# Expert weights in a ring of eight slots, two output buffers, gathers that do not wait for stores, and squares of two norms taken early

## What was changed

The weight ring has eight places: the six slots, one place in the region `spare` of the arena that the old block buffers held, and one made of `dead` and `apart`. Every matrix is read in chunks of 512 columns, and the fetches run eight ahead. The outputs of units alternate between two buffers, each with its own semaphore for its store; ScalarE waits for the store of two units back. GpSimd's loop runs in pairs of units: gather when the rows are turned, then store when the copy is there, with no wait for a store; an odd count gives one unit more of gather and store without matmuls. In norms 1 and 4 each tile is squared when it is updated, GpSimd adds the first seven, and TensorE sums that total and the eighth tile; the first half of the prompt columns is scaled ahead of the samples.

```diff
@@ -200,6 +200,9 @@
         hblk = [c2(D) for _ in range(2)]
         hbT = [c2(DT, P) for _ in range(2)]
         ysb = [c2(D) for _ in range(2)]
+        rows, hbt, *yout = (arena[:, i * 512:(i + 1) * 512] for i in range(4))
+        hbt = hbt.rearrange("p (j n) -> p j n", j=4)
+        spare = arena[:, 4 * 512:4 * 512 + 4096]
         sg = c2(FE)
         sgs_at = c2.at
...
@@ -336,6 +343,36 @@
         def state_rows(dram, h, t):
             return dram[0, :, h, t * P:(t + 1) * P, :].rearrange("b p v -> p b v")
+        RING = 8
+        def place_of(l, k):
+            n = k % RING
+            if n in (4, 5):
+                return "spare" if n == 5 else "dead"
+            return (L[l]["base"] + (n if n < 4 else n - 2)) % 6
+        def parts_of(l, k):
+            at = place_of(l, k)
+            if at == "dead":
+                return ((dead[:, 0:3072], 0), (apart.rearrange("p a b -> p (a b)")[:, 0:1024], 3072))
+            return ((spare if at == "spare" else W[:, at, :], 0),)
+        def chunk(l, k, i):
+            for part, first in parts_of(l, k):
+                if 0 <= i * 512 - first < part.shape[1]:
+                    return part[:, i * 512 - first:i * 512 - first + 512]
+        def landing(l, k):
+            at = place_of(l, k)
+            if isinstance(at, str):
+                n, each = 6 * l + k // RING + 1, 32 if at == "dead" else 16
+                return side_in[at], n * each
+            return slot_in[at], L[l]["counts"][at] + 16 * (k // RING + 1)
         def h_tile(t, i):
             return hT[:, t, i // 2, (i % 2) * P:(i % 2) * P + P] if i < 4 else hS[:, t, :]
...
@@ -476,6 +517,16 @@
             def norm_sum(k):
                 g = claim(("ss", k), "act")
+                if k in (1, 4):
+                    seven, eighth = (squares_at(k)[:, t, :, :] for t in (0, DT - 1))
+                    pe.wait_ge(seven_summed, k // 3 + 1)
+                    for a in range(2):
+                        mm(g[:, a, 0:HALF], ones, seven[:, a, :], True, False)
+                    pe.wait_ge(sq_ready, (k - (k > 3)) * DT + DT)
+                    for a in range(2):
+                        last = mm(g[:, a, 0:HALF], ones, eighth[:, a, :], False, True)
+                    last.then_inc(group_done, 1)
+                    return
                 for t in range(DT):
                     pe.wait_ge(sq_ready, (k - (k > 3)) * DT + t + 1)
                     for a in range(2):
@@ -486,7 +537,8 @@
             def wait_h(k):
-                pe.wait_ge(hs_ready, k + 1)
+                if k not in (1, 4):
+                    pe.wait_ge(hs_ready, k + 1)
                 h_seen[:] = [k, 0]
...
@@ -750,34 +803,30 @@
                 def unit(e, b):
-                    wg, wu, wd = (W[:, (base + 3 * e + j) % 6, :].rearrange("p (t n) -> p t n", n=(FE, FE, D)[j])
-                                  for j in range(3))
-                    slots = [(base + 3 * e + j) % 6 for j in range(3)]
-                    landed_at = [slot_count[i] + 16 * ((3 * e + j) // 6 + 1) for j, i in enumerate(slots)]
-                    w_in = [slot_in[i] for i in slots]
-                    pe.wait_ge(w_in[0], landed_at[0])
+                    w_in = [landing(l, 3 * e + j) for j in range(3)]
+                    pe.wait_ge(*w_in[0])
                     pe.wait_ge(s["hb_ready"], b + 1)
-                    project_chunk(psG, wg, 0).then_inc(s["gate_done"], 1)
-                    pe.wait_ge(w_in[1], landed_at[1])
-                    project_chunk(psU, wu, 0).then_inc(s["up_done"], 1)
+                    project_chunk(psG, 3 * e, 0).then_inc(s["gate_done"], 1)
+                    pe.wait_ge(*w_in[1])
+                    project_chunk(psU, 3 * e + 1, 0).then_inc(s["up_done"], 1)
                     pe.wait_ge(s["sg_ready"], b * 2 + 1)
-                    project_chunk(psG, wg, 1).then_inc(s["gate_done"], 1)
+                    project_chunk(psG, 3 * e, 1).then_inc(s["gate_done"], 1)
                     pe.wait_ge(s["hid_ready"], b * 2 + 1)
                     turn_hid(0)
-                    project_chunk(psU, wu, 1).then_inc(s["up_done"], 1)
+                    project_chunk(psU, 3 * e + 1, 1).then_inc(s["up_done"], 1)
                     pe.wait_ge(s["gathered"], b * 16 + 32)
                     turn_rows()
                     pe.wait_ge(s["hid_ready"], b * 2 + 2)
                     pe.wait_ge(s["hidT_ready"], b * 2 + 1)
                     turn_hid(1)
-                    pe.wait_ge(w_in[2], landed_at[2])
+                    pe.wait_ge(*w_in[2])
                     pe.wait_ge(s["yout_ready"], b + 1)
                     for c in range(2):
                         pe.wait_ge(s["hidT_ready"], b * 2 + (c + 1))
                         for h in range(2):
                             for d in range(2):
                                 last = mm(psY[UNIT * d:UNIT * d + UNIT, :],
-                                          hidT[:, c, h * UNIT:h * UNIT + UNIT], wd[:, 2 * h + c, d * 512:(d + 1) * 512],
+                                          hidT[:, c, h * UNIT:h * UNIT + UNIT], chunk(l, 3 * e + 2, 2 * (2 * h + c) + d),
                                           c == 0 and h == 0, c == 1 and h == 1)
                     last.then_inc(s["y_done"], 1)
@@ -793,8 +842,14 @@
                     if e in SHARED_AFTER:
                         shared_down(6)
                 for i in range(6):
-                    slot_count[i] += 16 * NE * 3 // 6
-                pe.wait_ge(s["yout_ready"], hi + 1)
+                    slot_count[i] += 16 * NE * 3 // RING
+                pe.wait_ge(s["y_done"], hi)
+                pe.sem_inc(s["gate_done"], 2)
+                pe.sem_inc(s["th_done"], 1)
+                pe.sem_inc(s["y_done"], 1)
+                pe.wait_ge(s["route_ready"], 2)
+                pairs = pe.value_load(units[0:1, NE:NE + 1], min_val=NE // 2, max_val=MAXUNIT // 2)
+                pe.wait_ge(s["yout_ready"], pairs * 2 + 1)
                 while shared_t[0] < DT:
                     shared_down()
...
@@ -1110,12 +1165,17 @@
             def norm(k, x_need, shift, same_x=False, between=None, out=hT):
                 if not same_x:
-                    act.wait_ge(x_updated, x_need)
+                    sq_at = squares_at(k) if k in (1, 4) else hT
                     for t in range(DT):
-                        act.activation(hT[:, t, :, :], xT[:, t, :, :], ACT.Square,
+                        act.wait_ge(x_updated, x_need - DT + t + 1 if k in (1, 4) else x_need)
+                        act.activation(sq_at[:, t, :, :], xT[:, t, :, :], ACT.Square,
                                        scale=D ** -0.5).then_inc(sq_ready, 1)
                     g = grp(("ss", k))
-                    act.activation(rs[:, :, :], xw(g), ACT.Sqrt, bias=cst("eps")).then_inc(freed, 1)
+                    for a in range(2):
+                        last = act.activation(rs[:, a, :], g[:, a, 0:HALF], ACT.Sqrt, bias=cst("eps"))
+                        if a == 0:
+                            last.then_inc(rms_ready, 1)
+                    last.then_inc(freed, 1)
                 if between is not None:
                     between()
                 if shift is not None:
...
@@ -1196,33 +1256,35 @@
                 def copy_rows(need):
                     act.wait_ge(s["th_done"], need)
-                    cp(hbT[0].rearrange("p t n -> p (t n)")[:, 0:4 * P], psT).then_inc(s["hb_ready"], 1)
-
-                def unit(b, first=False):
+                    cp(hbt.rearrange("p j n -> p (j n)"), psT).then_inc(s["hb_ready"], 1)
+                def unit(b, u, nth):
                     for c in range(2):
                         act.wait_ge(s["gate_done"], b * 2 + (c + 1))
                         act.activation(sg[:, c * P:(c + 1) * P], psG[:, c * P:(c + 1) * P], ACT.Silu).then_inc(s["sg_ready"], 1)
                     copy_rows(b + 2)
                     act.wait_ge(s["y_done"], b + 1)
-                    if not first:
-                        act.wait_ge(s["y_free"], b)
-                    cp(ysb[0][:, 0:512], psY).then_inc(s["yout_ready"], 1)
+                    if nth is not None:
+                        act.wait_ge(s["stored"][u], nth * 16)
+                    cp(yout[u], psY).then_inc(s["yout_ready"], 1)
                 act.sem_inc(s["yout_ready"], 1)
                 act.wait_ge(s["rows_out"][0], 48)
                 act.wait_ge(s["rows_out"][1], 32)
                 copy_rows(1)
-                unit(0, first=True)
-                act.wait_ge(s["route_ready"], 1)
-                total = act.value_load(units[0:1, NE - 1:NE], min_val=NE, max_val=MAXUNIT)
-                with act.Fori(1, total) as b:
-                    unit(b)
+                for u in range(2):
+                    unit(u, u, None)
+                act.wait_ge(s["route_ready"], 2)
+                pairs = act.value_load(units[0:1, NE:NE + 1], min_val=NE // 2, max_val=MAXUNIT // 2)
+                with act.Fori(1, pairs) as it:
...
```

(157 more changed lines are left out.)

## The program it belongs to

```python
def rmsnorm(x, g):
    return x * rsqrt(mean(x * x) + EPS) * g
...
        x = x + g1[:, None, :] * y
        h = modulate(rmsnorm(x, P['norm_ffn_g'][l]), sh2, sc2)
        x = x + g2[:, None, :] * moe_ffn(h, ...)
...
def moe_ffn(h, ...):      # per token: pick 1 of 4 groups, then the top 2 experts in it
    ...
    hid = silu(t @ w_gate[e]) * (t @ w_up[e]) * gates[e]     # 1024 -> 512
    routed = sum over e of hid @ w_down[e]                    # 512 -> 1024
    shared = (silu(t @ ws_gate) * (t @ ws_up)) @ ws_down
    return routed + shared
```

## Baseline

| what | before |
|---|---|
| median of 3 runs | 1798.76 us (1790.31 to 1802.14) |
| the profiled execution's own time | 1798.56 us |
| its span in the trace | 1797.0 us |
| PE (matmul) busy | 1611.2 us, 90% |
| VectorE, ScalarE, GpSimd busy | 466.0, 305.0, 191.9 us |
| moved by DMA | 383.40 MB, 213 GB/s over the span |
| chain that ended last | PE 50%, DMA 34%, VectorE 6%, issue 5% |
| largest lines of the chain | matmuls 47%, store `y_rows<-arena` 32% |

### One profiled run, no edit

One profiled execution on the slowest core, in us unless ns is written; L12 is line 12 of the kernel. 1 busy time (PEld: TensorE's weight loads), 2 busy tenths in 40 slices (PEclk: granted clock), 3 DMA queues, 4 the chain that ended last, 5 costly groups with the idle time before them and its releaser, 6 DMA issues.

```text
span 1797.0 us, 30729 instructions
## 1 busy us (share of the span) xinstructions
PE 1611.2 (90%) x12539; PEld 1191.9 (66%) x12539; DVE 466.0 (26%) x1212; ACT 305.0 (17%) x601; POOL 191.9 (11%) x289
## 2 busy tenths in 40 slices
PE   5999999999989899888857999989899898989876
PEld 4868768687668666666546766557787666666654
DVE  3224042250541000001025445451240000000015
ACT  3120110201140111111014223230130111111013
POOL 0100000000002111111020220000002111111120
PEclk9999999999999989999987999998989999999996
DMA  9956382664841968889952330107214868888942
GB/s 355 364 170 235 122 282 94 220 232 155 300 184 46 368 241 301 313 316 389 382 191 88 106 86 1 30 1 281 94 48 159 289 232 300 318 302 323 385 137 94
DMA packets 209333, 383.40 MB, mean 213 GB/s; under 512 B 30799, under 2 KB 77829, under 8 KB 209102
## 3 DMA queue, kind: packets, MB, share of 16 engines
q1 hardware_dynamic: 161300, 325.36, 49.9%
q0 software_dynamic: 35232, 39.76, 7.0%
q10 hardware_dynamic: 12698, 16.75, 2.7%
HBM read 348.83 MB, written 32.77 MB: 212 GB/s over the span
## 4 chain that ended last, share of the span: by engine, by line
PE 50%; DMA 34%; DVE 6%; issue 5%; POOL 2%; ACT 1%; POOLq 1%; DVEq 0%; SPq 0%; ACTq 0%
PE PS L413 47%; DMA y_rows<-arena 32%; POOL arena L1934 1%; DVE xT L1715 1%; DMA arena<-y_rows,didx 1%; PE PS L457 1%; DVE rs L1427 1%; DVE hT L1430 1%; PE PS L668 1%; PE PS L1012 1%; DVE wring L1788 1%; DMA arena<-x_sample 1%; DVE arena L1696 0%; POOL idxc L1930 0%; DVE arena L1874 0%
## 5 line engine op out<-in xcount | busy, mean ns | idle before, releaser
L413 PE MATMUL PS<-wring,arena 128*64 128x128 f32 (+4 forms) x7136 | 550.7, 317 | 23.1 <-ACT arena L1205 19.5
L413 PEld LDWEIGHTS PS<-wring,arena 128*64 128x64 f32 (+2 forms) x7136 | 389.6, 137 | 166.8 <-issue 128.9
L413 PE MATMUL PS<-hT,wring 128*128 128x260 f32 (+2 forms) x1696 | 371.7, 385 | 10.6 <-ACT hT L1125 9.9
L413 PEld LDWEIGHTS PS<-hT,wring 128*128 128x128 f32 (+1 forms) x1696 | 315.4, 191 | 63.9 <-issue 14.5
L1080 ACT ACTIVATE arena<-PS 128x512 f32<-128x512 f32 (+4 forms) x132 | 86.6, 658 | 756.9 <-PE PS L413 285.4
L1673 DVE TENSOR_TENSOR arena<-arena,PS 128x128 f32<-128x128 f32 x92 | 26.5, 288 | 381.2 <-PE PS L413 273.2
L413 PE MATMUL PS<-arena 128*128 128x128 f32 (+5 forms) x512 | 100.6, 397 | 2.2 <-DVE arena L1505 1.3
L413 PE MATMUL PS<-arena,wring 128*128 128x260 f32 (+1 forms) x448 | 95.4, 393 | 0.4 <-DVE arena L1756 0.4
L413 PEld LDWEIGHTS PS<-arena 128*128 128x128 f32 (+1 forms) x512 | 69.7, 199 | 36.4 <-issue 23.3
L413 PEld LDWEIGHTS PS<-arena,wring 128*128 128x128 f32 (+1 forms) x448 | 77.7, 186 | 16.8 <-issue 4.7
L735 PE MATMUL PS<-shape_tables_sb,arena 128*128 128x128 f32 x192 | 34.3, 305 | 56.1 <-DMA arena<-h_rows,idxc 54.1
(11 more groups left out here) (270 smaller groups left out, 1326.0 us busy)
## 6 DMA issues: line engine op xcount, KB each, us to landing
wring<-moe_w_gate SPq DMA_DIRECT2D x32, 2048.0 KB, 15.4
wring<-moe_w_up SPq DMA_DIRECT2D x32, 2048.0 KB, 19.3
wring<-moe_w_down SPq DMA_DIRECT2D x32, 2048.0 KB, 19.2
wring<-w_ada SPq DMA_DIRECT2D x24, 2048.0 KB, 14.0
wring<-ret_w_in SPq DMA_DIRECT2D x16, 1024.0 KB, 8.1
y_rows<-arena POOLq DMA_DIRECT2D x62, 256.0 KB, 12.2
wring<-state_ret SPq DMA_DIRECT2D x8, 1024.0 KB, 11.8
out_state_s<-wring ACTq DMA_DIRECT2D x8, 1024.0 KB, 11.0
```

The costliest lines, as they stand in the source:

```text
L413: return pe.matmul(out, lhsT=lhsT, rhs=rhs, start=start, stop=stop)
```

## On the chip

Run time went down by 5.5%.

The changed kernel takes 1696.91 us (median of 4 runs, 1694.62 to 1697.38) against 1795.35 us before (4 runs): a ratio of 0.9447 (95% interval 0.941 to 0.9484), or 98.4 us less.

What follows compares the result with a forecast made beforehand. It took the expert stages to be held by GpSimd's waits for stores, and by weights late in layer 0. Sum: 1798.8 - 50 (stages) - 11 (norms) - 2 (prompt scaling) = 1736 us, range 1712 to 1766 us.

Steps and rivals of the forecast that it cites:

- The term for the expert stages: Both expert stages: PE stands idle 81 us in all, of which 50 us would be won.
- Two buffers take the landing out of the loop: Expert stages: GpSimd's 250.2 us of waits for stores before the next output copy would leave the loop.
- PE's own work stays, 60 to 65% of its idle time is won, 50 us: Expert stages: PE's work unchanged, 50 us of its 81 idle us won; start, end, some weight waits keep the rest.
- Weights two matrices ahead, about 11 us per layer: Two further slots filled ahead of each expert stage: 4.2 MB, about 11 us of transfer per layer leaves the full DMA stretch.
- Norms, 11 + 2 us: Two norms ahead of the expert stages: shorter sums save 5.5 us each, scaling the prompt first perhaps 1 us each.
- GpSimd's additions hide: In each norm, GpSimd's additions run behind the last residual tiles while the sum shrinks from 7.27 to about 1.8 us.
- The feared side: Expert stages: gathers queue behind unfinished stores, rows come 2 us late in some 45 units, about 1830 us; slower chance 0.03.

## Review

### Why the prediction was wrong

It forecast 1736 us, 63 us less than the 1798.8 us known then, in a range of 1712 to 1766 us; the kernel took 1696.91 us, 98 us less. The direction and the place were right. The term for the expert stages was too small: it gave the wait for stores to the output buffer alone, it won too little of PE's idle time, and it put the change in PE's busy time at nothing.

- **Main cause.** Before, GpSimd waited for a store to land ahead of the index copy and gather, and all of that ahead of the next store. The chain of waits before, over one unit of layer 1 (start, length, what):

```profile
1447.55 11.84 DMA y_rows<-arena
1459.39 0.02 issue
...
1459.72 0.17 POOL idxc L1930
1459.94 0.57 issue
...
1460.71 0.74 POOL arena L1934
...
1461.72 11.10 DMA y_rows<-arena
```

  A landing of 12.7 us in the mean plus 2.3 us in series made 15.0 us per unit of layer 1, where PE needs 11.8 us for a unit (in the chain of waits after, the same step of two units in a row starts at 591.92 and at 603.69 us) and a unit of layer 1 took 12.6 us after the change, shared pieces included. With the waits for stores put back ahead of gather and copy, and the deep ring and early squares kept, the kernel took 1766.5 us, and with the wait ahead of the gather alone 1773.3 us, which the runs cannot tell apart: these waits are worth some 70 to 76 us of the 98. Of the rest, the ring of eight gives 19 us (1716.0 us with six slots) and the early squares 10 us (1706.8 us without).
- **"Two buffers take the landing out of the loop": this step failed.** The wait for the last store stood in GpSimd's program ahead of both the release of the buffer and the gather, and the prediction gave it to the buffer. With two buffers but the gather waiting, the kernel took 1773.3 us, 0.988 of before; with the gather free but the output's copy waiting for the last store, as with one buffer, 1731.8 us. While the gather waits, the second buffer gives nothing that the runs can show; once it is free, the buffer gives the last 35 us. The wait delayed what stood behind it in GpSimd's order, and moved behind the gather it cost 20 us in place of 76 (1717.4 us).
- **"PE's own work stays, 60 to 65% of its idle time is won, 50 us": this step failed too, in both terms.** The stages gave 96 us. The stretches after the change that match those of the forecast, which held 81 us of idle time before (length, busy us and records of each engine, clock, DMA share, GB/s):

```profile
585.00:887.00 302.00, 291.64 (x3406) 218.35 (x3402) 32.48 (x109) 38.50 (x88) 44.99 (x66) 0.99 0.95 344
1337.00:1641.00 304.00, 302.61 (x3588) 225.71 (x3585) 33.65 (x113) 40.85 (x93) 48.92 (x71) 1.00 0.91 328
```

  They hold 10.4 and 1.4 us of idle time: 85% was won, 69 us, since in layer 1 hardly any unit waits any more. Over the whole stages it is 68 us. The other 28 us, taken as zero, are busy time: the same records ran at a granted clock of 0.98 and 0.99 in place of 0.95, with most of PE's pauses gone. After one of the pauses that remain, PE ran at the lower of its levels:

```profile
863.18 3.59 PE L454 MATMUL PS<-wring,arena 128*64 128x128 f32 x32 [4.08 <-DMA wring<-moe_w_up]
866.60 1.92 PE L454 MATMUL PS<-arena 128*64 128x128 f32 x32
```

  This is the timeline of the changed kernel on PE. After 4.08 us of waiting for a weight matrix, 32 records took 3.59 us at a granted clock of 0.51, and the next 32 of the same shape 1.92 us at 1.00: the levels of 1.2 and 2.4 GHz. So a pause of 4.1 us cost about 1.7 us more in busy time. The Trainium skill (TensorE: Matmul & The Clock Gate, section "HAM oscillation — how this bites in real kernels") describes a kernel whose waits for DMA between groups of matmuls leave each next group cold; the trace agrees after this pause. Not every pause costs clock: with only the copy's wait for the last store put back, PE was idle for 31.5 us of layer 1's expert stage, most of it in pauses of 1 to 3 us, at a clock of 0.99. With the waits ahead of gather and copy both put back, it was idle for 39.8 us, at 0.96 and with 12.8 us more busy time than in the changed kernel. The Trainium skill (Perfetto Trace Analysis, "Identifying the Most-Contended Engine") calls matmul busy time no good measure of the distance to the engine's limit, because matmuls are pipelined; here it was none for another reason, as 28 us of it vanished at equal records with the clock.
- **Weights two matrices ahead, about 11 us per layer: right as a size.** With six slots in the changed kernel the stages were 12 and 9 us longer and the kernel 19 us. But the forecast's sum had no term for it beside the 50 us of the stages, of which it alone is two fifths. The late stretch of layer 0 stays limited by weights: DMA share 0.96, three waits of PE, 8.2 us.
- **Norms, 11 + 2 us: near in sum, and the step "GpSimd's additions hide" failed in layer 0.** With the old norms the changed kernel took 9.9 us more. From the last residual matmul to the start of the prompt's first reciprocal, layer 1 went from 11.3 to 3.6 us and layer 0 from 11.3 to 6.2 us, but part of that was lost again before the next projection: up to there layer 1 gained 5.6 us and layer 0 only 1.1. In layer 0 PE waited 1.26 us for ScalarE between the two halves of the turned columns and 2.40 us ahead of that projection; with the old norms it was 0.34 us, ahead of the projection alone. That makes 6.7 us in the two norms; where the rest of the 9.9 us comes from is not shown. In layer 0 the additions held VectorE up. The timeline of the changed kernel in layer 0, some rows of VectorE and GpSimd:

```profile
489.13 1.29 POOL L1991 TENSOR_TENSOR hT<-hT 128x520 f32<-128x520 f32 x1 [43.55 <-ACT hT L1171]
489.30 0.75 DVE L1516 SCALAR_TENSOR_TENSOR xT<-PS,mod,xT 128x512 f32<-128x512 f32 x1
489.97 0.47 DVE L1518 TENSOR_TENSOR xT<-xT,tmp 128x8 f32<-128x8 f32 x1
...
493.38 1.28 POOL L1991 TENSOR_TENSOR hT<-hT 128x520 f32<-128x520 f32 x1 [0.84 <-ACT hT L1171]
493.48 1.22 DVE L1518 TENSOR_TENSOR xT<-xT,tmp 128x8 f32<-128x8 f32 x1
...
500.42 2.94 PE L454 MATMUL PS<-hT,shape_tables_sb 128*128 128x260 f32 x8 [2.15 <-POOL hT L1991]
```

  VectorE's small addition L1518 takes 0.16 us beside an idle GpSimd. Started while GpSimd adds, it ends when GpSimd does: 489.97 + 0.47 = 490.44 against 490.42, 493.48 + 1.22 = 494.70 against 494.66. The larger L1516, with one operand in PSUM, kept its 0.75 us. The Trainium skill (SBUF — State Buffer, section "SBUF: two separate sides") says that VectorE and GpSimd share a port pair as an exclusive lock, which a VectorE operation with two SBUF inputs takes; the trace agrees. Squared tiles then started up to 2.6 us apart where residual tiles had come 1.75 us apart, the seventh square and its addition ran late, and the eight records, released by that addition, took 2.94 us, where 1.8 were forecast, after a pause of 2.15 us and at a granted clock of 0.65. In layer 1 the tiles are 7 us apart, the additions fall between them, and nothing of this is seen.
- **The feared side did not come.** It was that gathers would queue behind unfinished stores on the same queue. In layer 1 PE waited 24.6 us for gathered rows before the change, and 0.5 us after (views of waits, before and then after: total us, times, longest):

```profile
PE PS L735 <- DMA arena<-h_rows,idxc: 24.6, 9, 3.7
...
PE PS L788 <- DMA arena<-h_rows,idxc: 0.5, 1, 0.5
```

### What to carry to other kernels

Look at what stands behind a wait in the in-order program of its engine, not only at the buffer that the wait guards: the same wait for the same store cost 76 us ahead of a gather and 20 us ahead of the next store. Where a transfer's landing is in series with a loop, add the landing and everything between it and the next issue, and compare the sum with what the main engine needs per turn; the larger of the two is the pace. Where additions are moved to GpSimd, look for VectorE operations with two SBUF operands beside them. When pauses of TensorE go away, count a gain in its busy time as well as in its idle time, but look at the granted clock behind each pause first: one of 4.1 us here cost 1.7 us of busy time, while in one stage a dozen pauses of 1 to 3 us left the clock at 0.99.

### What the runs showed of the hardware

- The landing of a 256 KB store took 12.2 us (median) both before and after, with weights streaming at 290 to 340 GB/s beside it; pulling it out of the loop, not shortening it, made the gain. Single landings ran from 8.7 to 15.8 us in layer 1 of the kernel that waits for the last store ahead of the next one.
- GpSimd's addition of two 128x520 f32 tiles took 1.28 to 1.29 us, and it stretched a VectorE addition of 128x8 from 0.16 to as much as 1.22 us. The Trainium skill (GPSIMD Engine Reference, "Elementwise — side-by-side cycle accounting") states about 2.6 cycles per element; at its 1.2 GHz that is an estimate of 1.13 us for the 520 elements, and the trace shows 0.15 to 0.16 us more.
- The first projection of 64 records after the start took from 10.82 to 13.88 us, whatever the kernel's edits (10.82 before, with the old norms and with both waits; 12.36 with the wait ahead of the copy; 13.83 after). In the stretch from 20 to 35 us the granted clock was 1.00 before and 0.77 after, with nothing changed there. So about 3 us of a difference between two single profiles can come from the start alone.
